# Gelu groups ahead of the recurrence, a late fourth group, the initial state in the scan and a woven norm in an eight-core layer stack

### What is the reference?

```python
# DEPTH = 4, D_MODEL = D_RNN = 1024, D_FNET = 512, D_FF = 2816
h = rmsnorm(x, norm1_g) * (1.0 + scale1) + shift1
z = h @ w_in + b_in                       # x_r, y_r, x_f, gates g_a, g_b
x_r = depthwise_conv(x_r, conv_w, conv_b) # width 4
# rglru_direction, forward and backward, 4 heads of 256 channels:
r = sigmoid(xh @ wa + ba); i = sigmoid(xh @ wx + bx)
log_a = -LRU_C * r * softplus(-lam)
a = exp(log_a); b = sqrt(-expm1(2.0 * log_a)) * (i * x)
b[:, 0] += a[:, 0] * h0                   # backward: the last position
h = scan(h * a + b)
# block:
out_a = (rec * gelu(y_r)) @ w_lru_out
out_b = fourier_mix(x_f) @ w_fnet_out
x = x + gate1 * ((g_a * out_a + g_b * out_b) @ w_out)
h2 = rmsnorm(x, norm2_g) * (1.0 + scale2) + shift2
u, v = split(h2 @ ffn_w_in)
x = x + gate2 * ((silu(u) * v) @ ffn_w_out)
```

### What was edited?

Four things. The eight y groups of tiles 4 to 7, quarters 2 and 3, and their Gelu evictions move from the first head's steps to `first`, ahead of the recurrence. In a step, ScalarE evicts three of the four groups beside the gates before its square root; the fourth is evicted in the next step, between the tanh of gr and the exp (in a head's last step all four stay before the square root). The padding of the raw tiles by VectorE moves a step later. The initial state goes to the scan as `initial`, with the decay at segment starts multiplied by a 0 or 1 that depends on the core; two small products and one add become one small product. In `out_proj` the norm of the quarter before is spread over the tiles of the next one, and the squares left at the end of a stage are summed after the first group of the next.

```diff
 def beside(hd, st):
...
-    if hd == 0:
-        out += [("y", 4 + st, 0, 2), ("y", 4 + st, 0, 3)]
...
+    def squares(self, keep):
+        while len(self.later) > keep:
+            self.square(*self.later.pop(0))
...
     # Tensor.first
         for c in range(8):
             for q in range(2):
                 self.y_group(l, c, q, LOW)
+                self.squares(0)
...
-        for c in range(4):
+        for c in range(8):
             for q in (2, 3):
                 self.y_group(l, c, q, LOW)
...
     # Tensor.out_proj (the same in ffn, with 2 * l + 2)
                 ins.then_inc(g.full, 1)
-                if len(todo) > 1:
-                    self.out_square(l, *todo.pop(0))
-                todo.append((q, m))
-        for t in todo:
-            self.out_square(l, *t)
+                self.squares(1)
+                self.later.append((2 * l + 1, q, m))
...
     # Scalar.program, out_proj part (Vector: rstd and normed alike)
                 for m in range(8):
                     self.freed(("wo", l, m, q))
                     self.square(m, q)
-                if q in (1, 2):
-                    self.norm(2 * l + 1, q - 1)
+                    if q in (1, 2):
+                        if m == 1:
+                            self.std(2 * l + 1, q - 1)
+                        if 2 <= m <= 5:
+                            self.modulate(2 * l + 1, q - 1, 2 * m - 4)
+                            self.modulate(2 * l + 1, q - 1, 2 * m - 3)
...
     # Scalar.recurrence
                 self.tanh("gr", l, hd, st, p.a(s), p.derv(l, D_HBA + pidx))
+                if st:
+                    self.evict_beside(l, beside(hd, st - 1)[3])
                 self.freed(("gr", l, hd, st, 0))
                 self.freed(("gr", l, hd, st, 1))
...
                 if hd == 3:
+                    if s > 1:
+                        self.act.wait_ge(p.s_a2, s)
...
                 self.tanh("gi", l, hd, st, p.ib(s), p.derv(l, D_HBX + pidx))
-                for kind, i, c2, q in beside(hd, st):
+                for w in beside(hd, st)[:3 if st < 3 else 4]:
+                    self.evict_beside(l, w)
...
     # Vector.recurrence
                 if hd or st:
                     self.finish_step(l, hd * 4 + st - 1)
+                if hd == 3 and st:
+                    self.xf(l, st * 4 - 1)
...
+                if hd == 3:
+                    for i in range(3 if st < 3 else 4):
+                        self.xf(l, st * 4 + i)
                 c = (hd * 4 + st) // 2 - 1
                 if c >= 0 and st % 2 == 0:
                     self.both_ways(l, c)
                 if c >= 0 and st % 2:
                     self.gated(l, c)
-                if hd < 3 and st < 2:
-                    self.pads(l, hd + 1, st)
-                if hd == 3:
-                    for i in range(4):
-                        self.xf(l, st * 4 + i)
+                if hd < 3 and st in (1, 2):
+                    self.pads(l, hd + 1, st - 1)
...
     # Vector.finish_step
-        self.step(v.scalar_tensor_tensor(out=tn, in0=av, scalar=p.h0t[:, o:o + 1], in1=p.misct[:, M_SEL + d * 8:M_SEL + d * 8 + 8],
-                                         op0=ALU.mult, op1=ALU.mult))
+        self.step(v.tensor_scalar(out=av, in0=av, scalar1=p.misct[:, M_KEEP:M_KEEP + 1], scalar2=None, op0=ALU.mult))
         self.dve.wait_ge(p.s_om, s + 1)
         self.stepped()
         self.step(v.tensor_tensor(out=ib, in0=ib, in1=p.om(s), op=ALU.mult))
-        self.step(v.tensor_tensor(out=av, in0=av, in1=p.misct[:, d * 8:d * 8 + 8], op=ALU.mult))
-        self.stepped()
-        self.step(v.tensor_tensor(out=ibv, in0=ibv, in1=tn, op=ALU.add))
         self.stepped()
...
-            v.tensor_tensor_scan(out=p.hs(0), data0=a, data1=ib, initial=0.0, op0=ALU.mult, op1=ALU.add).then_inc(p.s_scan, 1)
+            v.tensor_tensor_scan(out=p.hs(0), data0=a, data1=ib, initial=h0, op0=ALU.mult, op1=ALU.add).then_inc(p.s_scan, 1)
```

More of the change, by code:

```diff
@@ L30 @@
 ND = 48
-M_KEEP, M_KEEPSEG, M_SEL = 0, 16, 17
+M_KEEP = 0
 B_RAW, B_CONV0, B_A, B_OM, B_CONV1, B_END = 0, 8320, 16512, 32896, 49280, 57472
@@ L136, in __init__ @@
         self.h0d = self.dram_in("h0", [128, L * 2 * 8])
-        self.misc = self.dram_in("misc", [128, 34])
+        self.misc = self.dram_in("misc", [128, 1])
         self.ada_w = self.dram_in("ada_w", [L, D, 6 * D])
@@ L164, in __init__ @@
         self.h0t = sb("h0t", [128, L * 2 * 8], F32)
-        self.misct = sb("misct", [128, 34], F32)
+        self.misct = sb("misct", [128, 1], F32)
         self.der = sb("der", [128, L * ND], F32)
@@ L179, in __init__ @@
         self.scrb = [sb("scrb%d" % i, [128, QW], BF16) for i in range(2)]
-        self.tiny = [sb("tiny%d" % i, [128, 8], F32) for i in range(2)]
         self.ps = Psum(nc)
@@ L410, in __init__ @@
         self.nada = 0
+        self.later = []
     def bank(self, key, among):
@@ L465, in program @@
         for q in range(NQ):
-            b = self.sums(0, q)
             for c in range(8):
-                self.square(b, c)
+                self.square(0, q, c)
         for l in range(L):
@@ L475, in program, with square @@
             self.ffn(l)
-    def square(self, g, c):
+        self.squares(0)
+    def squares(self, keep):
+        while len(self.later) > keep:
+            self.square(*self.later.pop(0))
+    def square(self, n, q, c):
         p = self.p
+        if c == 0:
+            self.sums(n, q)
+        g = p.ps.at[("ssq", n, q)]
         i = self.nsq
@@ L589, in recurrence @@
                     self.gates_r(l, hd, st + 1)
-                for w in todo[3:]:
-                    self.group_beside(l, w)
+                self.group_beside(l, todo[3])
                 for al, j in ada_jobs(l, hd, st):
@@ L602, in group_beside @@
             self.conv_group(l, i, cc, q, FILL)
-        elif kind == "xf":
+        else:
             self.xf_group(l, q, FILL)
-        else:
-            self.y_group(l, i, q, FILL)
     def fourier(self, l):
@@ L678, in out_proj @@
         p = self.p
-        todo = []
         for i in range(2):
@@ L724, in ffn @@
                             ins.then_inc(g.full, 1)
+                        self.squares(0)
                 self.gone(("u", l, hf, gi), g)
                 self.gone(("v", l, hf, gi), g)
-            acc = [self.sums(2 * l + 2, hf * 2 + qq) for qq in range(2)]
-            todo = []
             for mp in range(4):
@@ L742, in ffn @@
                         ins.then_inc(g.full, 1)
-                        while len(todo) > 1:
-                            self.square(*todo.pop(0))
-                        todo.append((acc[qq], m))
+                        self.squares(1)
+                        self.later.append((2 * l + 2, q, m))
                 self.gone(("f0", l, hf, mp), g)
                 self.gone(("f1", l, hf, mp), g)
-            for t in todo:
-                self.square(*t)
 class Scalar:
@@ L893, in recurrence, with evict_beside @@
                 self.tanh("gi", l, hd, st, p.ib(s), p.derv(l, D_HBX + pidx))
-                for kind, i, c2, q in beside(hd, st):
[L895 to L900, removed]
+                for w in beside(hd, st)[:3 if st < 3 else 4]:
+                    self.evict_beside(l, w)
                 self.act.wait_ge(p.s_a2, s + 1)
                 act.activation(out=p.om(s), in_=p.om(s), func=AF.Sqrt, bias=p.q25t[:], scale=-0.25).then_inc(p.s_om, 1)
+    def evict_beside(self, l, w):
+        kind, hd, cc, q = w
+        if kind == "xr":
+            self.xr(l, hd, cc, q)
+        elif kind == "conv":
+            self.conv(l, hd, cc, q)
     def tanh(self, name, l, hd, st, out, bias):
@@ L1020, in program @@
                     self.residual(("wo", l, m, q), l, 16, m, q)
-                if q in (1, 2):
-                    self.norm(2 * l + 1, q - 1)
+                    if q in (1, 2):
+                        if m == 1:
+                            self.rstd(2 * l + 1, q - 1)
+                        if 2 <= m <= 5:
+                            self.normed(2 * l + 1, q - 1, 2 * m - 4)
+                            self.normed(2 * l + 1, q - 1, 2 * m - 3)
             self.ffn(l)
@@ L1072, in pads @@
         raw = p.raw(cc)
-        keep = p.misct[:, 33:34]
+        keep = p.misct[:, M_KEEP:M_KEEP + 1]
         v.memset(raw[:, 0, 0:2], 0.0).then_inc(p.s_pad, 1)
@@ L1131, in finish_step @@
         a, ib = p.a(s), p.ib(s)
-        st = 0 if d == 0 else SEGW - 1
-        av, ibv = a[:, st::SEGW], ib[:, st::SEGW]
+        av = a[:, (0 if d == 0 else SEGW - 1)::SEGW]
         o = (l * 2 + d) * 8 + c
-        tn = p.tiny[s % 2][:]
-        self.step(v.scalar_tensor_tensor(out=tn, in0=av, scalar=p.h0t[:, o:o + 1], in1=p.misct[:, M_SEL + d * 8:M_SEL + d * 8 + 8],
-                                         op0=ALU.mult, op1=ALU.mult))
+        h0 = p.h0t[:, o:o + 1]
+        self.dve.wait_ge(p.s_exp, s + 1)
+        self.dve.wait_ge(p.s_a2, s + 1)
```

(16 more changed lines are left out.)

### What does the profiler show before the change?

The page is one execution under the profiler, slowest core; times in us unless marked ns, Lnnn a source line. Parts: engine busy times, 40 slices in busy tenths (PEclk is TensorE's granted clock), DMA queues, the critical chain, the costliest instruction groups (busy, mean ns, idle before and its releaser), DMA issues.

```text
span 4764.7 us, 55745 instructions; the slowest of 8 cores (4751.4 to 4764.7 us)
## 1 busy us (share of the span) xinstructions
PE 4142.0 (87%) x20256; PEld 1888.0 (40%) x20256; DVE 2085.0 (44%) x2449; ACT 1864.6 (39%) x2252; POOL 496.4 (10%) x579
## 2 busy tenths in 40 slices
PE   2766898999987699899997679999999668989998
PEld 0323443444433254344443244444444224434443
DVE  2377634313248843422226873341314786342222
ACT  3567323212167732322237752331215783232111
POOL 1122110000102111000011111000010001100000
PEclk9877899999997899999998889999999889999999
DMA  7397544365626453446455544525652104443644
GB/s 145 35 91 71 90 48 71 55 97 90 114 30 69 39 100 48 64 63 120 66 100 56 51 68 64 83 36 76 114 71 64 25 1 81 45 71 60 87 95 80
DMA packets 567992, 337.17 MB, mean 71 GB/s; under 512 B 305712, under 2 KB 551472, under 8 KB 564656
## 3 DMA queue, kind: packets, MB, share of 16 engines
q0 software_dynamic: 549760, 255.89, 43.4%
q1 hardware_dynamic: 17968, 77.72, 4.7%
HBM read 555.60 MB, written 33.82 MB: 124 GB/s over the span
## 4 chain that ended last, share of the span: by engine, by line
PE 81%; ACT 7%; DVE 5%; issue 4%; DMA 3%; another core or an unknown queue 0%; POOL 0%; DVEq 0%; ACTq 0%; POOLq 0%
PE ps_all L438 81%; DMA scr<-ada_w 2%; ACT W L902 1%; ACT L908 1%; ACT W L908 1%; DVE ps_all L1037 1%; DMA RG<-ada_w 1%; ACT L902 1%; ACT H L828 1%; DVE scr L1052 1%; DVE X L1150 1%; ACT scrb L812 1%; DVE X L1107 1%; ACT X L908 0%; ACT L839 0%
## 5 line engine op out<-in xcount | busy, mean ns | idle before, releaser
L438 PE MATMUL ps_all<-H,RG 128*128 128x512 bf16 x4608 | 1016.7, 379 | 0.7 <-issue 0.2
L438 PE MATMUL ps_all<-H,X 128*128 128x512 bf16 x3968 | 916.8, 387 | 2.8 <-DVE W L1215 2.5
L438 PEld LDWEIGHTS ps_all<-H,RG 128*128 128x128 bf16 x4608 | 450.3, 98 | 544.8 <-issue 3.0
L438 PE MATMUL ps_all<-W,X 128*128 128x512 bf16 x1536 | 443.4, 426 | 210.6 <-ACT W L908 209.0
L1243 DVE TENSOR_TENSOR W<-scr,ps_all 128x512 bf16<-128x512 f32 x352 | 242.1, 688 | 845.7 <-PE ps_all L438 843.1
L438 PEld LDWEIGHTS ps_all<-H,X 128*128 128x128 bf16 x3968 | 394.9, 100 | 492.4 <-issue 42.2
L812 ACT ACTIVATE scrb<-X 128x512 bf16<-128x512 f32 x288 | 180.0, 630 | 786.8 <-DVE X L1030 735.2
L1030 DVE SCALAR_TENSOR_TENSOR X<-ps_all,mod,X 128x512 f32<-128x512 f32 x256 | 190.7, 750 | 673.0 <-PE ps_all L438 673.0
L438 PE MATMUL ps_all<-W,RG 128*128 128x512 bf16 x2112 | 474.1, 379 | 0.0
L954 ACT ACTIVATE scr<-ps_all 128x512 f32<-128x512 f32 x352 | 208.1, 591 | 649.9 <-PE ps_all L438 649.8
L438 PE MATMUL ps_all<-W 128*128 128x512 bf16 x1728 | 418.0, 389 | 0.0
(11 more groups left out here) (96 smaller groups left out, 3864.0 us busy)
## 6 DMA issues: line engine op xcount, KB each, us to landing
RG<-ffn_w_in POOLq DMA_DIRECT2D x64, 1024.0 KB, 13.1
scr<-ada_w POOLq DMA_DIRECT2D x176, 256.0 KB, 6.3
RG<-ffn_w_out POOLq DMA_DIRECT2D x48, 704.0 KB, 8.5
xs<-X SPq DMA_DIRECT2D x12, 2048.0 KB, 8.2
X<-xs SPq DMA_DIRECT2D x12, 2048.0 KB, 10.8
X<-xT SPq DMA_DIRECT2D x8, 2048.0 KB, 19.6
X<-w_in POOLq DMA_DIRECT2D x64, 256.0 KB, 6.8
W<-ffn_w_in POOLq DMA_DIRECT2D x16, 1024.0 KB, 11.1
```

The costliest lines, as they stand in the source:

```text
L438: return self.nc.tensor.matmul(self.p.ps.t[:, b, c0:c1], lhsT=lhsT, rhs=rhs, start=start, stop=stop)
```

### What were the times without the change?

| what | value |
|---|---|
| time, median of 2 runs | 5065.64 us (5039.66 to 5091.61) |
| the profiled execution's own time | 4765.71 us |
| its span, slowest core | 4764.7 us |
| PE busy | 4142.0 us (87%) |
| DVE busy | 2085.0 us (44%) |
| ACT busy | 1864.6 us (39%) |
| mean granted TensorE clock of core 5 | 0.938 |

### What was predicted before the run?

Recurrence steps were taken as bound by VectorE, some 14.5 us, and in layer 0 by ada_w transfers. Recurrence 66, norm 64 plus 10, squares 24 and a few us made about 165: 5065.6 - 165 = 4900 us, range 4770 to 4990.

### Faster or slower?

New time over old: 0.953, so faster.

The changed kernel takes 4549.9 us and the kernel before 4769.8 us (medians of 11 and 10 runs), 220 us or 4.6% less; the ratio is 0.953 (0.951 to 0.956). Some runs of these kernels were several per cent longer, with a lower granted clock on the cores of a die, as the two behind the 5065.6 us of the table were by their times; the ratios and the times of the experiments leave such runs out, and the two medians without them are 4549.1 and 4767.5 us.

A forecast was written before the change was run, and what follows sets the result against it.

The forecast's parts named there:

- TensorE waits under the square root, and the late eviction hides that: Recurrence steps: with the fourth group evicted a step later, its matmuls and the next gates run beneath ScalarE's square root.
- A step falls from 17.4 to 15 us, 36 us per layer: Recurrence of layer 1: fifteen steps take 261 us, 17.4 each; 15 each expected, 36 us less, as VectorE becomes the bound.
- The smaller VectorE steps: Small VectorE steps were expected to save a few us.
- The moved Gelu groups cost 14 us ahead of each recurrence: Eight Gelu evictions leave the steps; their 64 matmuls, 14 us, are paid ahead, leaving net 22 us in layers 1 to 3.
- In layer 0 the transfers hold the step, and nothing is gained: Recurrence of layer 0: ada_w transfers hold the step at a DMA share of 0.86, so no gain was expected.
- The norm: 8 us of stall twice per layer and 10 us for the clock, 74 us: Output projection: weaving cuts stalls of about 12.9 us to some 5, eight times 8 us, plus 10 for the clock.
- The late squares hide 2.2 us at three ends per layer, 24 us: The squares' tail, 2.2 us at three ends per layer, hides under the next groups: 24 us.
- The total of 165 us: Whole kernel: all expected gains together come to about 165 us, 3.3%.
- The level, 4900 us in a range of 4770 to 4990: Whole kernel: 5065.6 - 165 = 4900 us, carrying over a median 300 us above the profiled execution; range 4770 to 4990.
- The rival, that steps stay at 17.4 us because VectorE and the transfers set them: Recurrence steps unchanged, moved Gelu groups add 55 us, norm stalls remain: 5120 us; slower by over 2% had chance 0.04.

### Why was the prediction right in kind and wrong in size?

The step that put the forecast outside its range is the level it started from. It took the kernel before at 5065.6 us, 300 us above its profiled execution, and carried that over, where the kernel before took 4769.8 us beside the changed one. In the gain itself, 165 us forecast and 220 measured, two terms failed: the recurrence of layer 0, put at nothing, gave 17 us net, and the recurrence of the other layers gave 53 us more than its term, mostly at the two ends of the stage, which the sum left out.

The main cause of the 220 us is the fourth group's eviction leaving its place ahead of the square root. In that place it makes ScalarE wait for the last group of TensorE, and then TensorE and VectorE wait for ScalarE. With that part alone undone the kernel took 4661.0 us against 4549.9 us, 111 us, half of the gain. The norm woven into the output projection is worth 71 us (4620.8 us without it), the Gelu groups ahead of the recurrence 44 us (4593.8 us with them back in the steps), the state in the scan 13 us (4563.3 us). These sum to more than the change gained, 239 us against 220 with the late squares not yet counted. Most likely the parts overlap: beside the early eviction, the Gelu move and the smaller VectorE work together gained only some 21 us over the kernel before in the first and recurrence stages of all four layers.

- **TensorE waits under the square root, and the late eviction hides that.** Right. With the eviction early, ScalarE waited 2.77 us for the fourth group and TensorE then 6.09 us for the tanh. Late, the wait was 2.64 us in the same kind of step. VectorE's waits for the square root were 153.8 us before, 35.1 us after, and 134.5 us with the early eviction put back. A kernel that evicted the fourth group directly behind the square root (in the last head, where VectorE evicts, still late) took 4565.8 us and kept 95 of the 111 us: the order against the square root does it, not the distance of a whole step.
- **A step falls from 17.4 to 15 us, 36 us per layer.** The rate was right, the sum too small. From the first table load for tanh to the fifteenth, layer 1 takes 244.1 us before and 205.3 us after, 14.7 us per step, 39 us less. But the stage in layers 1 to 3 gained 52 to 54 us, because the sum left out its two ends. The first step, from the first tanh to that first table load, went from 19.5 to 12.7 us, having lost a Gelu with its table load and the wait for the groups, and the early eviction; with only the latter put back it took 15.9 us. From the last table load for tanh to the first eviction of the Fourier branch, 39.4 us became 32.0 us. The smaller VectorE steps, put at a few us, are in these times and gave 13 us.
- **The moved Gelu groups cost 14 us ahead of each recurrence.** Right: 12.2 to 15.0 us. What they gave back in the steps was not summed by itself: 18.6 to 28.7 us per layer, so that the move is a net gain of 44 us.
- **In layer 0 the transfers hold the step, and nothing is gained.** Wrong, and here the reasoning failed. The prediction took a DMA share of 0.86 over 240 to 320 us as a bound. In the changed kernel the same stretch shows 0.99 and 101 GB/s where it was 88. The share left room, and it is an average over 80 us in a stage whose demand varies. The recurrence of layer 0 became 32 us shorter, 17 us net of the Gelu groups. With the early eviction alone put back it lost 13 of the 32 us, against 34 us in each other layer. In this stage TensorE's waits for the ada_w blocks fell only from 92.6 to 86.9 us and are most of its waits, while it waits less than 6 us for the tanh in either kernel. So the transfers hold TensorE there, which most likely damps the gain, but they do not cancel it.
- **The norm: 8 us of stall twice per layer and 10 us for the clock, 74 us.** Right: 71 us with the norm put back in one block, 64 us by the stages. In layer 1 the stage became 16.8 us shorter; 15.0 us of it are TensorE's waits for squares, from 19.1 to 4.1 us, and the rest goes with the granted clock, from 0.90 to 1.00. The time between the square root's table load and the next square fell from 13.0 to 6.2 us, near the 12.9 and 5 us of the prediction, but TensorE's own longest wait there had been 9.6 us.
- **The late squares hide 2.2 us at three ends per layer, 24 us.** Too high. The FFN stages gained 16 us in all; nothing else of the change touches them, though no run undid this part alone. The end of the output projection gained nothing: with the norm in one block and the squares late, that stage took 85 to 86 us, as before the change.
- **The total of 165 us.** Measured 220. By stage the recurrence with the first stage gave 136 us where the sum had 66; 17 us of the gap is layer 0, and 53 us the ends and the faster step in layers 1 to 3. The norm and the squares were forecast at 98 us, and their stages gave 80.
- **The level, 4900 us in a range of 4770 to 4990.** Wrong. The table's median lay 300 us above the profiled execution, and the prediction carried that over as if the kernel had it. Six of the eight other runs of the same kernel in this comparison took 4762 to 4771 us, the level of the profiled execution. Taken from there, the forecast gain gives 4600 us, still 50 us above the measured time.
- **The rival, that steps stay at 17.4 us because VectorE and the transfers set them.** It fell, though not by far: VectorE is now busy 227 of 250 us in the recurrence of layer 1, so that hiding more of TensorE's work there most likely has little left to give.

The Trainium skill, "ScalarE: Activation LUTs", section "What ACT_TABLE_LOAD costs", gives 1283 ns for a table load and 1380 ns more for a drain at each switch. The trace agrees on the first, 1.28 us. It does not show the second: the square root that started at 1412.24 us and took 2.00 us is followed by the load at 1414.26 us, and this by the tanh at 1415.56 us.

### What carries over to other kernels?

Where an engine evicts banks and also does work that another engine waits for, look at what stands in its queue ahead of that work: an eviction of the producer's last group can make both engines wait for each other in turn. Here, moving that one eviction behind the work was worth 111 us, and taking two small VectorE instructions out of each step 13 us. Count a pipeline's first and last pass apart from its period. Read a DMA share below 1 as room until a run shows otherwise, and hold a median against the profiled execution before its level is carried into a forecast.

### What did the runs show of the hardware?

- A shorter wait did not keep the clock up. After 2.64 us of waiting in the changed kernel, four matmuls still took 1.86 us, as after 6.09 us (1.87 us) with the early eviction; just before that wait eight took 1.89 us. The granted clock was 0.50 (1.2 GHz) over the 1.8 us after the wait and 1.00 (2.4 GHz) over the 1.7 us of the eight. Over the recurrence of layer 1 it rose from 0.82 only to 0.87.
- A wait of the same length did not always lower it. In the output projection of layer 1 TensorE waited 2.76 us for a square at 1846.95 us and then ran eight matmuls in 1.89 us, at 1.00 over the whole stage. Ahead of this wait it had run full-width matmuls for 20 us without a wait; in the recurrence it had waited for the tanh five times in the 75 us before, and the last 24 matmuls before the wait were one column wide. Which of these matters, no run here separates.
- The scan of 2048 elements from a per-partition initial state took 4.48 us, and 4.42 us from the constant zero.
